# Woven work of a three-branch attention block: other shares before, in and after its stages, and evenly spaced score chunks

## What was changed

The change moves work and computes the same. `PER_UNIT` goes from 1 to 2 for the query units of C; the total of 32 steps stays, so the last items of A have fewer. In the index stage 12 instead of 24 matmuls stand in front. In B 12 instead of 48 stand at the end. `due` spreads the next item's score chunks over all ticks. In every attention stage the woven matmuls of the end come before the last product with the values on TensorE, and VectorE's part of them before the gating of the last item. The change in `spread_over` only writes its first place apart, and the one in the output rows of a matmul names the same rows.

```diff
-PER_UNIT, PER_C, PER_TURN, PER_A = 1, 1, 1, 2
+PER_UNIT, PER_C, PER_TURN, PER_A = 2, 1, 1, 2
...
-    def spread_over(units, places, front, end):
+    def spread_over(units, places, front=0, end=0):
...
-            upto = total if i == len(places) - 1 else front + (total - front - end) * i // (len(places) - 2)
+            if i == 0:
+                upto = front
+            elif i == len(places) - 1:
+                upto = total
+            else:
+                upto = front + (total - front - end) * i // (len(places) - 2)
...
-        st.woven = spread_over(beside, range(-1, len(st.parts) + 1), PRODUCTS, 0)
+        st.woven = spread_over(beside, range(-1, len(st.parts) + 1), PRODUCTS // 2)
...
             unit(role, src, col, **more)
-            select_bits(g, PER_UNIT)
+            select_bits(g, 1)
...
-        attention("b", g, branch_units(0, g, 2, 12) + branch_units(1, g, 0, 2), 24, 48)
+        attention("b", g, branch_units(0, g, 2, 12) + branch_units(1, g, 0, 2), 24, 12)
...
-            at = [n * ticks // (len(after) + 2) for n in range(len(after))]
+            at = [n * ticks // len(after) for n in range(len(after))]
             if st.slots < 4:
                 at = [max(at[n], min(ticks - 1, (c + size - 1) // (2 * P)) if e else 0) for n, (e, c, size, _) in enumerate(after)]
...
-                        last = nc.tensor.matmul(bank[0:v.shape[1], col], v, pr[:, p],
+                        last = nc.tensor.matmul(bank[0:P if branch == "c" else HD, col], v, pr[:, p],
...
+                    beside(st, (len(items), 0))
                     for done, group in behind:
                         products(done, branch, group)
-                    beside(st, (len(items), 0))
...
+                    aside(st, (len(items), 0))
                     gated(items[-1], branch)
-                    aside(st, (len(items), 0))
```

## What the kernel has to compute

```python
def _hybrid_layer(x, mem, ...):
    h = _rmsnorm(x, g_in)
    (a_q, a_k, a_v, a_z, b_q, b_k, b_v, b_qi, b_ki, b_wi, b_z,
     c_q, c_z, gates) = jnp.split(h @ w_in, _split_points(), axis=-1)
    # A: window of 2 chunks of 64, 8 heads, sinks
    y_a = _sliding_window_sink_attention(a_q, a_k, a_v, attn_sinks)
    # B: index scores over all earlier keys, the 256 best of them, 8 heads on one key head
    #    score = sum_h relu(qi_h @ ki.T) * w_h ; sel = top_k(score, 256) ; softmax over sel
    y_b = _dsa_sparse_attention(b_q, b_k, b_v, b_qi, b_ki, b_wi)
    # C: 4 heads on 256 memory tokens
    y_c = _memory_cross_attention(c_q, m_k, m_v)
    ys = jnp.stack([y_a * silu(a_z), y_b * silu(b_z), y_c * silu(c_z)], axis=2)
    u = jnp.einsum('bsnc,ncd->bsnd', ys, w_branch)
    merged = jnp.sum(sigmoid(gates) * u, axis=2)
    return x + merged @ w_out
```

## Where the time went without the edit

| what | value |
|---|---|
| time, median of 3 runs | 3120.95 us (3117.73 to 3124.12) |
| the profiled execution | 3120.95 us, span 3119.2 us |
| PE (TensorE matmul) busy | 2658.7 us, 85% |
| DVE (VectorE) busy | 1815.2 us, 58% |
| ACT (ScalarE) busy | 1307.0 us, 42% |
| branch A attention of the last group, 2445 to 2584 us | PE 112.08, DVE 118.33, ACT 93.08 us busy of 139 |
| branch B attention of the last group and its end, 2653 to 2983 us | PE 269.48, DVE 210.16, ACT 133.91 us busy of 330 |

### Profiler output for the unedited kernel

One profiled execution on the slowest core, in us unless ns is written; L12 is line 12 of the kernel. 1 busy time (PEld: TensorE's weight loads), 2 busy tenths in 40 slices (PEclk: granted clock), 3 DMA queues, 4 the chain that ended last, 5 costly groups with the idle time before them and its releaser, 6 DMA issues.

```text
span 3119.2 us, 38034 instructions
## 1 busy us (share of the span) xinstructions
PE 2658.7 (85%) x13660; PEld 2202.7 (71%) x13660; DVE 1815.2 (58%) x4076; ACT 1307.0 (42%) x2490; POOL 397.7 (13%) x309
## 2 busy tenths in 40 slices
PE   5898988888889999898888888989888878777896
PEld 4676777766768778776767777767666666666775
DVE  3365756333767676216767767631587796666621
ACT  4354634432635344214636434521375571433411
POOL 3333233431000000100000000010000000000010
PEclk8999999989999999999989999989998899989998
DMA  4565564674443422553332421145423223000044
GB/s 149 165 194 171 174 211 142 216 227 138 157 139 105 153 75 68 173 189 131 107 116 95 135 75 41 48 154 190 149 88 115 88 96 128 28 28 28 31 158 156
DMA packets 169706, 392.32 MB, mean 126 GB/s; under 512 B 12848, under 2 KB 95792, under 8 KB 159536
## 3 DMA queue, kind: packets, MB, share of 16 engines
q1 hardware_dynamic: 169520, 389.89, 38.3%
HBM read 301.76 MB, written 88.08 MB: 125 GB/s over the span
## 4 chain that ended last, share of the span: by engine, by line
PE 51%; DVE 21%; ACT 13%; issue 9%; DMA 2%; POOL 2%; SPq 0%; DVEq 0%; ACTq 0%; POOLq 0%
PE PJ L725 36%; PE TR L626 6%; PE PV L692 5%; ACT signs L886 3%; DVE above L1320 2%; DVE ptL L1250 2%; ACT ptH L875 2%; ACT prob L852 2%; DVE prob L1211 2%; ACT prob L862 2%; DVE nmx L1221 2%; PE SC L635 1%; PE SC L636 1%; DVE flags L1387 1%; DVE qst L1187 1%
## 5 line engine op out<-in xcount | busy, mean ns | idle before, releaser
L725 PE MATMUL PJ<-hH,pairs 128*128 128x512 f32 (+1 forms) x3584 | 1176.2, 398 | 36.3 <-DVE merged L1295 11.2
L725 PEld LDWEIGHTS PJ<-hH,pairs 128*128 128x128 f32 x3584 | 690.1, 194 | 177.1 <-issue 28.1
L725 PE MATMUL PJ<-hL,pairs 128*128 128x512 f32 (+2 forms) x1792 | 710.9, 397 | 0.0
L886 ACT ACTIVATE signs<-score,bits 128x384 int8<-128x384 f32 (+7 forms) x256 | 335.7, 1311 | 291.5 <-DVE bits L1334 283.0
L1250 DVE TENSOR_TENSOR ptL<-TR,ptH 128x512 fp32r<-128x512 f32 (+1 forms) x384 | 257.3, 670 | 268.6 <-ACT ptH L875 267.1
L725 PEld LDWEIGHTS PJ<-hL,pairs 128*128 128x128 f32 (+1 forms) x1792 | 348.7, 195 | 64.2
L875 ACT ACTIVATE ptH<-TR 128x512 fp32r<-128x512 f32 (+1 forms) x384 | 221.2, 576 | 375.1 <-PE TR L626 374.2
L1320 DVE TENSOR_SCALAR_CACHE_REDUCE above<-score,bits 128x256 uint8<-128x256 f32 (+10 forms) x280 | 348.2, 1244 | 9.9
L725 PE MATMUL PJ<-ysH,pairs 128*128 128x512 f32 x768 | 274.2, 418 | 78.5 <-ACT sg L912 56.4
L626 PE MATMUL TR<-identR,prob 128*128 128x128 f32 x1480 | 234.3, 280 | 75.7 <-ACT prob L852 49.3
L626 PEld LDWEIGHTS TR<-identR,prob 128*128 128x128 f32 x1480 | 184.1, 143 | 141.8 <-ACT prob L852 66.2
(11 more groups left out here) (198 smaller groups left out, 3765.5 us busy)
## 6 DMA issues: line engine op xcount, KB each, us to landing
pairs<-w_split SPq DMA_DIRECT2D x444, 512.0 KB, 3.8
w_split<-pairs SPq DMA_DIRECT2D x74, 1024.0 KB, 4.8
raw<-in_w_in SPq DMA_DIRECT2D x106, 256.0 KB, 5.5
xs<-in_x SPq DMA_DIRECT2D x4, 2048.0 KB, 9.9
rows<-in_x SPq DMA_DIRECT2D x4, 2048.0 KB, 8.5
out<-rows SPq DMA_DIRECT2D x4, 2048.0 KB, 7.6
raw<-in_w_branch SPq DMA_DIRECT2D x24, 256.0 KB, 5.9
memkv<-mem_scratch SPq DMA_DIRECT2D x3, 2048.0 KB, 13.4
```

Source lines behind the costliest of these rows:

```text
L725: done = nc.tensor.matmul(PJ[(st.u + half * up) % 2][0:min(st.width, P), 0:st.n_tok], lhs, rhs[:, row, 0:st.n_tok], start=(n % 12 == 0 and ...
L886: nc.scalar.activation(signs[:, 0:keys], score[:, tt, 0:keys], ACT.Sign, bias=thr.bitcast(F32)[:, tt:tt + 1], scale=-1.0, accum_out=cnt[:, ...
```

## On the chip

Change in run time: +2.6%.

The changed kernel takes 3201.12 us (median of 4 runs, 3196.14 to 3204.87) against 3119.34 us before (median of 4): a ratio of 1.0263, 95% interval 1.0239 to 1.0287, or 82 us slower.

What follows compares the result with a forecast made beforehand. B's attention was taken as bound by TensorE in groups 1 and 2, by the score, mask, exponential, transpose chain in group 3. 39 + 25 - 12 - 4 = +48 us, taken as 40: 3160 us; no range, slower 0.80, counter-case 3100 us.

Steps and rivals of the forecast that it cites:

- Late score chunks: B's attention: the next item's last score chunk on the last tick makes TensorE wait; +39 us over groups 0 to 2.
- this wait at an item boundary: B's attention: TensorE waits for mask and exponential, 16 x 1.4 us in group 2, 16 x 0.8 us in group 1.
- a chunk that comes two ticks later: B's attention: the next item's last score chunk moves to the last tick from two ticks earlier.
- Counts beside the query units: Eight counts instead of four beside C's query units, part given back in branch A: net +25 us.
- the units themselves: C's query units: VectorE gets 19 us more in group 3, about 12 in group 2, about 4 in group 1.
- C itself: C behind its query units: the forecast had no term for a longer C.
- A 10 us back: End of branch A's attention: gives back about 10 us in all of the added counting time.
- The weave: Matmuls moved from the end of B and the indexer's front: 12 us and 4 us gained.
- Fewer matmuls at the end of B: End of B: 36 of 48 matmuls (8.2 us) move into the attention, perhaps 40% filling waits; 4 x 3 = 12 us gained.
- the wait for y: End of B: the 3.7 us wait for the halves of y stays or grows by a microsecond.
- The 12 matmuls taken from its front: In front of the indexer: twelve fewer matmuls gain about 1 us a group, 4 us.
- the discount of 8 us: Whole kernel: +48 us taken as 40, since late scores may partly meet other waits.

## Afterwards

### Why the prediction came out too low

The changed kernel took 3201.12 us against 3119.34, a ratio of 1.0263 (1.0239 to 1.0287), or 82 us more; the forecast was 3160 us, some 40 more. The direction was right, and so were the two places of the loss, but both were sized too small and the gain beside them too large. Two parts of the change make the whole loss, each shown by itself in the kernel before: the new spacing of the score chunks alone cost 51 us (ratio 1.0165, 1.0142 to 1.0188), and two threshold steps beside each of C's query units alone cost 43 us (1.0138, 1.0113 to 1.0162). All of the weave together, without these two, gained 5 us (0.9983, 0.9968 to 0.9997). The three add up to 89 us, near the 82 of the whole.

**Late score chunks: right cause, sized at 39 us, measured at 51.** The new spacing puts the last score chunk of the next item on the last tick of the present one, and TensorE then waits for that item's exponentials. The step that failed is this wait at an item boundary, taken as 1.4 us in group 2 and 0.8 in group 1. It was 2.0 and 1.4 us (29.4 and 20.9 us over 15 boundaries, against 0.6 and 2.2 us in all before). The forecast also spoke of a chunk that comes two ticks later; by `due` it is one tick in group 1 and in about half of group 2, and that was enough. Putting only the last chunk of each item on the last tick, and leaving all others, cost 57 us and gave the same waits, 23.1 and 28.7 us. The size was missed because the forecast named only the mask and the exponential behind the score. On the last tick of 9 of the 15 items VectorE has selection work of the next 128 queries ahead of the mask. The timeline of the changed kernel around the longest of these waits in group 2 (start us, us, engine, line, operation, out<-in):

```profile
2027.56 1.29 POOL L1040 TENSOR_TENSOR merged<-merged,sg 128x512 f32<-128x512 f32 x1 [6.66 <-DVE sg L1299]
2027.75 1.51 DVE L1393 TENSOR_SCALAR flags<-flags,small 128x1536 f16<-128x1536 f16 x1
2028.13 0.39 PE L729 MATMUL PJ<-hH,pairs 128*128 128x512 f32 x1
2029.30 1.82 DVE L1394 SCALAR_TENSOR_TENSOR flags<-score,bits,flags 128x1536 f16<-128x1536 f32 x1
2031.15 0.68 DVE L1215 CUSTOM_DVE_ANT_0 prob<-SC,score,lows 128x448 f32<-128x448 f32 x1
...
2031.94 0.88 ACT L856 ACTIVATE prob<-prob,lows 128x704 f32<-128x704 f32 x1 [4.56 <-DVE lows L1215]
...
2032.97 0.66 PE L630 MATMUL TR<-identR,prob 128*128 128x128 f32 x4 [4.45 <-ACT prob L856]
...
2034.75 0.63 PE L729 MATMUL PJ<-hL,pairs 128*128 128x512 f32 x1
```

TensorE ends its last matmul at 2028.5 and then waits 4.45 us: two selection operations (1.51 and 1.82 us) stand in front of the 0.68 us mask, then come 0.88 us of exponential. With the mask put ahead of the selection in the changed kernel, the waits of groups 1 and 2 fell from 50.3 to 29.3 us, to 0.8 us a boundary in group 1 and 1.1 in group 2, near the 0.8 and 1.4 of the forecast, and the kernel took 3156.52 us (ratio to before 1.0119, 1.0086 to 1.0152). Part of that gain, 22.8 us of B in groups 0 and 3, is outside the two groups that the new spacing had lengthened most.

The last line of the timeline shows a second price. A matmul of the same shape takes 0.63 us shortly after the wait and 0.39 us before it; the granted clock was 1.00 from 2026 to 2033 us and 0.50 from 2034 to 2037 us, the levels 2.4 and 1.2 GHz. With the spacing alone, the same 1289 matmuls of B's attention in group 2 were busy 211.36 us instead of 202.39, at a mean granted clock of 0.95 instead of 0.98 of 2.4 GHz. The forecast had no term for that. The Trainium skill, page "TensorE: Matmul & The Clock Gate", section "HAM oscillation — how this bites in real kernels", tells of a kernel in which waits between tiles throw TensorE back to half clock again and again. By these lines the trace agrees, though not every wait here had a fall behind it.

**Counts beside the query units: right cause, sized at +25 us net, measured at +43.** The forecast of 35 us for the units themselves came close to the measured 36.7 us, in part by luck: the last group lost 15.4 us instead of 19, and the first group, for which nothing was forecast, 5.2 us. VectorE, which takes 5.2 us for a step in group 3 (4.7 in the forecast), passed a unit with two steps in 11.0 us there, where TensorE needs 5.5. Two steps of the sum failed. It put C itself at nothing, but the second step behind the last unit stands ahead of VectorE's first maxima of C: C grew by 20.4 us, the largest single miss. Taking away that one step brought C back to 0.1 us above before, and the loss from 43 to 25 us. And it gave A 10 us back, where the counts alone shortened the stretch between C and B by 15.6 us. Here too TensorE lost clock: in C of group 3 the granted clock was 0.82 instead of 0.96, and the same 169 matmuls were busy 37.28 instead of 31.70 us.

**The weave: forecast 16 us gained, measured 5.** Fewer matmuls at the end of B did what was forecast: B with its end became 12.6 us shorter, against 12, and in the last group the wait for y, the gated output of B, went from 3.7 to 3.9 us. The step that failed is the index stage. The 12 matmuls taken from its front were to gain 4 us, but the stage itself became 13.3 us longer over the four groups, which is all that its front had saved. TensorE did have free time there: in the four stages it waited 18.4 us for ScalarE's rectified scores before, and 23.3 us with the weave alone. But in groups 1 to 3 the scores start sooner than they can be used, because VectorE still ends the last norm of the group before: its first addition of scores comes 7.0 us behind the first matmul of the scores before and 9.1 us with the weave alone. That is some 6 of the 13.3 us; why the matmuls did not fill the other waits is not shown.

**The sum.** The terms gave +48 us, and the forecast took 40, for late scores that might meet other waits. They did meet one: 8.9 us of waits for a free score bank in group 2 went away. The lower clock took as much again (9.0 us more busy time), so the discount of 8 us was not due. Late scores 12 us too low, counts 18, weave 11 and this discount are 49 us, against the 41 that were missing (3201 against 3160 us); the three parts alone also add up to 7 us more than the whole, which their intervals allow.

### What to carry to other kernels

When work for the next item is spread over the ticks of the present one, its last piece sets the date: count back from the moment at which the next item is wanted, through each engine of the chain and through whatever stands in front of it in that engine's own order. One piece one tick too late cost as much here as all of them. Before a small serial step is put beside a matmul stage, compare its whole period (5.2 us here with all small operations, so 10.4 us for two) with that of the stage (5.5 us), and look at what the last one of them stands in front of; a stage in which the engine has room can still end with a queue.

### What the runs showed of the hardware that was not expected

Short waits went with a lower clock. With the spacing alone, TensorE waits once per item, every 11 us in group 1 (1.5 us in the mean, at most 2.5) and every 16 us in group 2 (2.0 us, at most 3.8), and the mean granted clock of B's attention went from 1.00 to 0.97 in group 1 and from 0.98 to 0.95 in group 2. In B's attention of group 1 the clock fell to its lower level three times (it was 0.50 from 1124.5 to 1127.5, from 1151.8 to 1154.8 and from 1220.2 to 1223.2 us), each time within 1.0 us of the end of a wait of 2.0 to 2.5 us. After two other waits of 2.5 us it did not fall.

In the timeline above, the selection operation on 1536 half-precision flags took 1.51 us while GpSimd was adding (2027.56 to 2028.85). At the corresponding place of the run with the mask ahead of the selection, where the addition ran from 1996.21 to 1997.49 us, VectorE's timeline shows it at the very end of that:

```profile
1996.75 0.68 DVE L1215 CUSTOM_DVE_ANT_0 prob<-SC,score,lows 128x448 f32<-128x448 f32 x1 [0.27 <-PE SC L640]
...
1997.36 0.62 DVE L1393 TENSOR_SCALAR flags<-flags,small 128x1536 f16<-128x1536 f16 x1
1998.01 1.82 DVE L1394 SCALAR_TENSOR_TENSOR flags<-score,bits,flags 128x1536 f16<-128x1536 f32 x1
```

It took 0.62 us there, and 0.61 us in the kernel before (at 1956.38 us) and in four of the other runs, where GpSimd had no work beside it. With the weave alone GpSimd's addition still ran for 0.32 us behind its start, and it took 0.73 us. In these runs it mattered which of the two started first: on 256 flags the same operation took 2.44 us in the kernel before, where GpSimd's addition had begun 0.03 us ahead of it, and 0.29 us with the counts alone, where the addition began 0.17 us behind it. The Trainium skill, page "Perfetto Trace Analysis", section "Optimizing Scalar/DVE Operations", says that GpSimd and VectorE share a port to SBUF, which some VectorE operations hold alone; these times fit that, and no run here changed GpSimd's work by itself. By 1.51 less 0.61 us, some 0.9 us of the 4.45 us wait above is an estimate of what the addition cost there.
